# Input projections of a hybrid block: f32 products replaced by three fp32r products of split operands, q and k moved behind the recurrent heads

## The diff under test

h is split once, as it is made, into `h_hi` and `h_lo`, by all of ScalarE, VectorE and GpSimd; the plain `hT` is gone. The weights of each projection are split after they land: by ScalarE (copy to fp32r) and VectorE (subtraction). Each f32 product of the input projections becomes three fp32r products: high by high, high by low, low by high. To make room, the values v go to DRAM after their projection and come back ahead of the attention; q and k are projected after the heads instead of between their products; the raw chunks have two buffers and their parts three. Buffers of the attention and the merge move, and with them the time at which the first merge weights can be loaded.

```diff
-        keep_high, keep_low = over("keep_high", A_HG, 3072), over("keep_low", A_HG + 3072, 3072)
-        triangles = over("triangles", A_HG + 10240, 2 * P)
+        keep_high, keep_low = over("keep_high", A_QK, 3072), over("keep_low", A_QK + 3072, 3072)
+        triangles = over("triangles", A_W + 2048, 2 * P)
+        tokw_high = {"i": over("tok_w_high_i", A_HG, 4096), "v": over("tok_w_high_v", A_HG + 8192, 4096)}
+        tokw_low = {"i": over("tok_w_low_i", A_HG + 4096, 4096), "v": over("tok_w_low_v", A_QK + 4096, 4096)}
+        chunk_high, chunk_low = ([over(f"chunk_w_{nm}{r}", A, 1024) for r, A in enumerate(at)] for nm, at in
+                                 (("high", (A_W + 1024, A_QK + 4096, A_QK + 6144)),
+                                  ("low", (A_W + 2048, A_QK + 5120, A_QK + 7168))))
...
-        hT = part(A_HT, KD, T)
+        x_square = part(A_HT, TT, D)
         xt = part(A_O, TT, D)
         ada_w = [part(A_HG + 4096 * q, KD, BANK) if q < 3 else part(A_VI, KD, BANK) for q in range(4)]
-        qT, kT = part(A_QK, PAIRS, T), part(A_QK + 4096, PAIRS, T)
-        tok_w = {"i": part(A_QK, KD, BANK), "v": part(A_QK + 4096, KD, BANK)}
-        tok_out = {"v": part(A_VI, TT, BANK), "i": part(A_VI + 4096, TT, BANK)}
-        vtok, itok = tok_out["v"], tok_out["i"]
-        chunk_w = [part(A_W + 1024 * r, KD, P) for r in range(4)]
+        qT, kT = part(A_HG, PAIRS, T), part(A_HG + 4096, PAIRS, T)
+        tok_w = {"i": part(A_QK + 4096, KD, BANK), "v": part(A_W, KD, BANK)}
+        tok_out = {"v": part(A_O, TT, BANK), "i": part(A_QK, TT, BANK)}
+        vtok, itok = part(A_HG + 8192, TT, BANK), tok_out["i"]
+        tw_hi, tw_lo = ({nm: part(0, KD, BANK, of=w[nm]) for nm in ("i", "v")} for w in (tokw_high, tokw_low))
+        chunk_w = [part(A_W + 3072 * r, KD, P) for r in range(2)]
+        cw_hi, cw_lo = ([part(0, KD, P, of=w) for w in ring] for ring in (chunk_high, chunk_low))
...
+            for t in range(TT // 2):
+                job("pt", "i", TT // 2 * half + t)
         for t in range(TT):
-            job("pt", "i", t)
+            job("pt", "v", t)
         chunks, pend = [], []
 
         def proj(kind, cc, half):
@@ -294,43 +309,37 @@
                     job(*pend.pop(0))
 
 
-        spare = [("pt", "v", t) for t in range(TT)] + [(kind, cc, half) for kind in ("sq", "sk")
-                                                       for cc in range(PAIRS) for half in range(2)]
-
-        def fill(count):
-            for _ in range(count):
-                if spare:
-                    f = spare.pop(0)
-                    if f[0] == "pt":
-                        job(*f)
-                    else:
-                        proj(*f)
-
-        def hgmm(h, after_kv, after_oh, after_on):
+        spare = [(kind, cc, half) for kind in ("sq", "sk") for cc in range(PAIRS) for half in range(2)]
+
+        def hgmm(h, between_kv, between_oh):
+
             for q4 in range(2):
                 job("ktr", h, q4)
-            fill(1)
             job("sc", h)
+            proj(*between_kv)
             for g4 in range(4):
                 job("kv", h, g4)
-            fill(after_kv)
+            proj(*between_oh)
             for half in range(2):
                 job("oh", h, half)
-            fill(after_oh)
             for half in range(2):
                 job("on", h, half)
-            fill(after_on)
 
         for h in range(HEADS_HG):
-            for kind in ("f", "q"):
-                for half in range(2):
-                    proj(kind, h, half)
-            if h >= 1:
-                hgmm(h - 1, 2, 1, 1)
-            for half in range(2):
-                proj("g", h, half)
-        fill(3)
-        hgmm(HEADS_HG - 1, 2, 1, len(spare))
+            proj("f", h, 0)
+            proj("f", h, 1)
+            proj("q", h, 0)
+            if h == 0:
+                proj("q", h, 1)
+                proj("g", h, 0)
+            else:
+                hgmm(h - 1, ("q", h, 1), ("g", h, 0))
+            proj("g", h, 1)
+        for _ in range(3):
+            proj(*spare.pop(0))
...
+            sp.wait_ge(tw_lo_ready, 8)
             for n, (kind, cc) in enumerate(chunks):
-                if n >= 4:
-                    wait_filled(sp, "pj", *chunks[n - 4], 1)
+                if n >= 2:
+                    sp.wait_ge(cw_lo_ready, n - 1)
                 c0 = col[kind] + P * cc
-                sp.dma_start(chunk_w[n % 4], w_in_v[:, :, c0:c0 + P]).then_inc(chunk_in[n % 4], 16)
+                sp.dma_start(chunk_w[n % 2], w_in_v[:, :, c0:c0 + P]).then_inc(chunk_in[n % 2], 16)
+                if n == 1:
+                    for t in range(TT):
+                        wait_emptied(sp, where["pt", "v", t])
+                        sp.dma_start(v_d[P * t:P * t + P, :], tok_out["v"][:, t, :]).then_inc(v_out, 16)
+            sp.wait_ge(hg_done, HEADS_HG)
+            sp.wait_ge(v_out, 16 * TT)
+            sp.dma_start(vtok, v_d.rearrange("(t p) n -> p t n", p=P)).then_inc(v_in, 16)
...
+            load_merge(0, ("gs", "bs"))
             sp.wait_ge(p_ready, NS)
             wait_filled(sp, "o", NS - 1)
+            load_merge(0, ("gh", "bh"))
...
-                        pe.wait_ge(tokw_in[which], 16)
-                    if t == 0 and which == "i":
-                        wait_emptied(pe, where["tr1", KD - 1, 1])
-                        wait_emptied(pe, where["tr1", KD - 2, 1])
+                        pe.wait_ge(tw_lo_ready, 4 if which == "i" else 8)
+                    if which == "i" and t % (TT // 2) == 0:
+                        done = 1 + t // (TT // 2)
+                        pe.wait_ge(h_hi_ready, KD * done)
+                        pe.wait_ge(h_lo_dve, KD // 2 * done)
+                        pe.wait_ge(h_lo_pool, KD // 2 * done)
+                    rows = slice(P * t, P * t + P)
                     for k in range(KD):
-                        last = mm(pb[:, :], hT[:, k, P * t:P * t + P], tok_w[which][:, k, :], k == 0, k == KD - 1)
+                        mm(pb[:, :], h_hi[:, k, rows], tw_hi[which][:, k, :], k == 0, False)
+                        mm(pb[:, :], h_hi[:, k, rows], tw_lo[which][:, k, :], False, False)
+                        last = mm(pb[:, :], h_lo[:, k, rows], tw_hi[which][:, k, :], False, k == KD - 1)
                 elif kind == "pj":
                     _, which, cc, half = j
                     ci = chunk_at[which, cc]
-                    pe.wait_ge(chunk_in[ci % 4], 16 * (ci // 4 + 1))
+                    pe.wait_ge(cw_lo_ready, ci + 1)
+                    cols = slice(BANK * half, BANK * half + BANK)
                     for k in range(KD):
-                        last = mm(pb[:, :], chunk_w[ci % 4][:, k, :], hT[:, k, BANK * half:BANK * (half + 1)],
-                                  k == 0, k == KD - 1)
+                        mm(pb[:, :], cw_hi[ci % 3][:, k, :], h_hi[:, k, cols], k == 0, False)
+                        mm(pb[:, :], cw_hi[ci % 3][:, k, :], h_lo[:, k, cols], False, False)
+                        last = mm(pb[:, :], cw_lo[ci % 3][:, k, :], h_hi[:, k, cols], False, k == KD - 1)
...
+                        pe.wait_ge(v_in, 16)
...
+            def tok_w_high(which, done):
+
+                act.wait_ge(tokw_in[which], 16)
+                act.wait_ge(ada_slice, 4 * KD)
+                for q in range(4):
+                    ks = slice(2 * q, 2 * q + 2)
+                    act.copy(tw_hi[which][:, ks, :], tok_w[which][:, ks, :]).then_inc(tw_hi_ready, 1)
+
+            def chunk_w_high(ci):
+
+                act.wait_ge(chunk_in[ci % 2], 16 * (ci // 2 + 1))
+                if ci >= 3:
+                    wait_filled(act, "pj", *chunks[ci - 3], 1)
+                act.copy(cw_hi[ci % 3], chunk_w[ci % 2]).then_inc(cw_hi_ready, 1)
...
-                        act.copy(h_hi[:, k, :], hT[:, k, :]).then_inc(h_hi_ready, 1)
+                if j == ("pt", "i", 0):
+                    tok_w_high("i", 0)
+                    tok_w_high("v", 4)
+                if j == ("pt", "v", 4):
+                    chunk_w_high(0)
+                if kind == "pj" and j[3] == 0:
+                    ci = chunk_at[j[1], j[2]]
+                    if ci == 0:
+                        wait_filled(act, "pt", "v", TT - 1)
+                        chunk_w_high(1)
+                    if ci + 2 < len(chunks):
+                        chunk_w_high(ci + 2)
...
+                        if u >= 4:
+                            act.wait_ge(h_lo_pool, u // 2 - 1)
+                        A(h_raw[u % 4], pb[:, :], ACT.Identity, bias=sh1[:, k:k + 1],
+                          scale=s1[:, k:k + 1]).then_inc(act_evac, 1)
+                    wait_emptied(act, n)
+                    act.copy(h_hi[:, k, BANK * half:BANK * half + BANK], h_raw[u % 4]).then_inc(h_hi_ready, 1)
...
+                        act.wait_ge(hg_done, HEADS_HG if which == "sk" and cc >= 2 else HEADS_HG - 1)
...
+            def chunk_w_low(ci):
+
+                dve.wait_ge(cw_hi_ready, ci + 1)
```

(147 more changed lines are left out.)

## The computation

```python
h = rms_norm(x, norm1_g[l]) * (1 + scale1) + shift1
proj = h @ w_in[l]
sb_q, sb_k, sb_v, hg_f, hg_i, hg_q, hg_g, g_sb, g_hg = jnp.split(proj, splits, axis=-1)
q = rms_norm(heads(sb_q, SB_HEADS), sb_q_norm_g[l])
k = rms_norm(heads(sb_k, SB_HEADS), sb_k_norm_g[l])
o_sb = stick_breaking_attention(q, k, heads(sb_v, SB_HEADS))
o_hg = hgrn2_chunkwise(heads(hg_q, HG_HEADS), heads(hg_f, HG_HEADS), heads(hg_i, HG_HEADS),
                       heads(hg_g, HG_HEADS), lower_bounds[l].reshape(HG_HEADS, HG_HEAD_DIM), hg_norm_g[l])
merged = (jax.nn.sigmoid(g_sb) * (o_sb @ w_branch_sb[l])
          + jax.nn.sigmoid(g_hg) * (o_hg @ w_branch_hg[l]))
x = x + gate1 * (merged @ w_out[l])
# then a second norm, a router, a shared expert and 64 routed experts
```

## Where the time went without the edit

| quantity | value |
|---|---|
| device time, median of 3 runs | 2678.21 us (2676.38 to 2678.81) |
| the profiled execution's own time | 2676.58 us |
| its span | 2674.6 us |
| TensorE (PE) busy | 2498.4 us (93%) |
| VectorE (DVE) busy | 1619.0 us (61%) |
| ScalarE (ACT) busy | 1042.1 us (39%) |
| GpSimd (POOL) busy | 673.4 us (25%) |
| granted TensorE clock, mean | 0.965 |

### Its profile

How to read it: one execution, slowest core, us unless ns; L and a number is a source line. 1 busy time by engine, 2 the same in 40 slices (tenths; PEclk the granted TensorE clock), 3 DMA queues, 4 the chain that set the end, 5 groups by cost and what they waited for, 6 DMA issues and landing times.

```text
span 2674.6 us, 32215 instructions
## 1 busy us (share of the span) xinstructions
PE 2498.4 (93%) x9360; PEld 1585.5 (59%) x9360; DVE 1619.0 (61%) x2237; ACT 1042.1 (39%) x1424; POOL 673.4 (25%) x736
## 2 busy tenths in 40 slices
PE   3999999988889998899759999999999999999998
PEld 3445545534456666355347777777777777777775
DVE  6022143578943332236447878778787787877876
ACT  3022132358841110111035455554545545455553
POOL 0000000037721010111733333333333333333332
PEclk9998898889999999998979999999999999999999
DMA  8010010010023331500449997899989766755565
GB/s 285 8 32 8 16 32 16 16 32 1 1 83 106 95 110 47 201 32 24 158 131 281 274 263 189 221 298 315 264 245 270 185 148 173 206 135 140 127 175 143
DMA packets 242279, 366.88 MB, mean 137 GB/s; under 512 B 22000, under 2 KB 189936, under 8 KB 234544
## 3 DMA queue, kind: packets, MB, share of 16 engines
q1 hardware_dynamic: 203360, 265.63, 29.7%
q0 software_dynamic: 38864, 100.52, 18.6%
HBM read 539.94 MB, written 75.69 MB: 230 GB/s over the span
## 4 chain that ended last, share of the span: by engine, by line
PE 82%; DVE 5%; ACT 5%; POOL 3%; issue 3%; DMA 2%; SPq 0%; POOLq 0%; DVEq 0%; ACTq 0%
PE ps L585 76%; PE ps L778 4%; ACT tmp L852 3%; POOL slot_table L1611 3%; DMA region<-in_w_ada 1%; ACT region L852 1%; PE ps L795 1%; DVE tmp L1105 1%; DVE gate_parts L1312 1%; DMA region<-in_w_out 1%; DVE sqx L1291 0%; DVE h_low L1307 0%; PE ps L736 0%; POOL keep_low L1578 0%; DVE tmp L1065 0%
## 5 line engine op out<-in xcount | busy, mean ns | idle before, releaser
L585 PE MATMUL ps<-region 128*128 128x512 f32 (+9 forms) x3496 | 1342.8, 556 | 48.4 <-ACT region L852 14.6
L585 PEld LDWEIGHTS ps<-region 128*128 128x128 f32 (+2 forms) x3496 | 581.1, 192 | 678.7 <-issue 596.7
L585 PE MATMUL ps<-gate_up_parts,rows_high 128*128 128x512 f32 x2032 | 680.0, 416 | 3.0 <-DVE rows_low L1486 3.0
L1495 DVE TENSOR_TENSOR gate_up_parts<-gate_up,gate_up_parts 128x1024 fp32r<-128x1024 f32 x512 | 591.4, 1217 | 1.8 <-ACT gate_up_parts L1029 1.7
L1029 ACT CAST gate_up_parts<-gate_up 128x1024 fp32r<-128x1024 f32 x512 | 498.6, 1050 | 54.3 <-DMA out_rows<-region 39.0
L585 PEld LDWEIGHTS ps<-gate_up_parts,rows_high 128*128 128x128 f32 x2032 | 382.6, 188 | 136.0 <-issue 59.8
L852 ACT ACTIVATE region<-ps 128x256 f32<-128x256 f32 (+2 forms) x179 | 76.3, 428 | 837.6 <-PE ps L585 828.9
L585 PE MATMUL ps<-gate_up_parts,rows_low 128*128 128x512 f32 x1016 | 399.0, 393 | 0.0
L1645 POOL DMA_INDIRECT out_rows<-region,tmp x127 | 227.9, 1795 | 387.7 <-DVE region L1479 296.6
L1479 DVE SCALAR_TENSOR_TENSOR region<-ps,tmp,region 128x512 f32<-128x512 f32 x254 | 190.7, 751 | 170.8 <-PE ps L585 170.8
L585 PEld LDWEIGHTS ps<-gate_up_parts,rows_low 128*128 128x128 f32 x1016 | 191.0, 188 | 41.5
(11 more groups left out here) (217 smaller groups left out, 1833.8 us busy)
## 6 DMA issues: line engine op xcount, KB each, us to landing
gate_up<-in_w_e_gate SPq DMA_DIRECT2D x128, 1024.0 KB
gate_up<-in_w_e_up SPq DMA_DIRECT2D x128, 1024.0 KB
region<-in_w_e_down SPq DMA_DIRECT2D x127, 1024.0 KB
region<-in_w_in SPq DMA_DIRECT2D x36, 512.0 KB, 4.3
region<-in_w_ada SPq DMA_DIRECT2D x64, 256.0 KB, 2.7
region<-in_w_ada SPq DMA_DIRECT2D x4, 2048.0 KB, 16.5
region<-in_x SPq DMA_DIRECT2D x16, 512.0 KB, 14.9
out_rows<-region SPq DMA_DIRECT2D x9, 512.0 KB, 2.7
```

The costliest lines, as they stand in the source:

```text
L585: return pe.matmul(o, l, r, start=start, stop=stop, skip_group_check=skip)
L1495: dve.tensor_tensor(gu_lo[b][:, ks, :], e_gu[b][:, ks, :], gu_hi[b][:, ks, :].bitcast(F32), ALU.subtract).then_inc(w_lo, 1)
```

## Forecast, written ahead of the run

The prediction took TensorE, nearly alone, to bound the kernel where the change acts. Its terms, 95 - 10 - 16 - 2 = 67 us saved, gave 2611 us as likeliest, between 2590 and 2642 us.

## Measured

New time over old: 0.9898, so faster.

| | before | after |
|---|---|---|
| device time, median | 2678.51 us (2676.38 to 2680.87, 4 runs) | 2652.57 us (2649.1 to 2653.7, 4 runs) |
| ratio | | 0.9898, 95% interval 0.9886 to 0.991 |
| span of the profiled execution | 2674.6 us | 2650.6 us |
| granted TensorE clock, mean | 0.965 | 0.955 |

A forecast was written before the change was run, and what follows sets the result against it.

The forecast's parts named there:

- That TensorE bounds these stages: Where the change acts: TensorE binds nearly alone, busy without a gap in both windows, longest waits 7.0 and 5.4 us.
- That the products save 95 us: Input projections: 448 f32 products of about 0.86 us become three fp32r products of 0.65 us, about 95 us off.
- That 10 us are lost around the first tiles: Start of projections: first tile about 6 us later behind copies and subtraction, some 4 us more at h's second half.
- That the heads lose 16 us to shorter cover: Heads: three half chunks of 5.2 us cover the chain, not four of 6.9; 2 to 3 plus 1 to 2 us a head.
- the sum took every stretch at full clock: Whole forecast: terms of 95, 10, 16 and 2 us, with no term for TensorE's clock.
- That the merge comes out even, and spill and chunk splitting hide: Merge: 5.4 us of splitting wait goes, late weights cost about the same; spill and splitting hide under 10 us a chunk.
- the last 2 us: End of the forecast sum: 2 us given back, subtracted after the 10 and 16 us, without a stated place.

## Afterwards

### Why the time fell by 26 us and not by 67

The main cause of what was measured: an input projection product costs TensorE 0.68 us as three fp32r products where it cost 0.858 us in f32, which is 80 us for 448 of them, and about 54 us of that came back. Some 21 us came back because the faster products no longer cover the work beside them. With plain f32 products put back into the changed kernel it took 2711.5 us, 59 us over the changed one; its stage of projections and heads was 58.9 us longer, which is the 80 us of pace less 13 us of idle time and 8 us of clock that only the faster products bring. The other 31 to 33 us are the price of splitting and of the new layout, and are paid with slow products too: with plain f32 products the changed kernel is 31 us slower than the kernel before with only its job order changed (2711.5 against 2680.3 us). Most of them are the items below: 18 us around the first tiles, 6 at the output weights and 6 in the experts.

**That TensorE bounds these stages, so that what a projection costs it is what it costs the kernel: right for the kernel before, too simple for the one after.** The stage shrank with the pace of the products, but by 59 us for 80 us of work, and reordering them moved the kernel by 14 us.

**That the products save 95 us (0.86 less 0.65 us a product): right in kind, too large by 15 us.** The f32 side was right. The spacing of the fp32r weight loads was taken as 0.22 us from two lines that stand 0.23 us apart (800.29 and 800.52), and three of them as 0.65 us. Over nine spacings it is 0.227 us, and three are 0.68 us: the difference is 0.178 us, 80 us for 448.

**That 10 us are lost around the first tiles: too small.** The first tile starts 7.4 us later (6 were forecast), behind the splitting of its weights. At the fifth tile, for which 4 us were forecast, 6.8 us are waited for, and 3.7 us of transposes now stand in the stream ahead of it: 18 us in all. That ScalarE's work on the v weights is the cause of the wait was tested and fell: putting it later left the wait at 6.8 us.

**That the heads lose 16 us to shorter cover: right in kind, too large, and only in part where it was put.** Idle time within the stage went from 12.4 to 30.7 us, and without the 6.8 us at the fifth tile that is 11.5 us more. The transposes of the heads wait 0.9, 3.4 and 2.9 us for the elementwise chain, which three half chunks of 5.44 us do not cover. The largest wait, 7.2 us, is that for the norm of the attention's first q chunk, behind ScalarE's part of the last chain, which two half chunks have to cover. That this term and the one before it together, 26 us forecast and 29 measured, came out close is luck: one was 8 us too small, the other 4 to 5 too large.

**The step that failed: the sum took every stretch at full clock.** It priced a gap by its length. The trace before already showed a gap of 2.2 us followed by a stretch of 3.4 us at half clock, and windows with a clock of 0.90. In the changed kernel 101 us of the stage ran at half clock instead of 70. At half speed that is worth 16 us, which the sum had at nothing. Of the 31 us more at half clock some 24 stand behind or in gaps: at the first and the fifth tile, at the transposes of two heads and at the first q norm. That gaps do this was shown for two of them by putting one half chunk of q ahead of the heads' first products, nothing else: idle time fell by 7.7 us, time at half clock by 15.4 us, the kernel by 14 us to 2638.3 us, and the transposes that ran at 0.50 ran at 1.00. Some 10 us more, less 2 at the border to the attention, stand at the small products themselves, 64 columns wide: the clock falls within them in both kernels, but for 13.7 to 17.1 us before and 17.1 to 20.5 us after (17.1 each in the second trace of the changed kernel); why longer was not tested.

**What the sum did not have at all: 6 us at the output weights and 6 us in the experts.** The first is shown: the new layout let the load of the norm's gains wait for VectorE, and the output weights stood behind it in the queue; with the two loads swapped the wait for the output weights went from 13.9 to 7.4 us and the kernel to 2645.3 us. The second was seen in every build of the changed kernel (20.4 against 20.3 us for two expert tiles) and is not explained.

**That the merge comes out even, and spill and chunk splitting hide: right.** 5.3 us for late weights replaced 5.4 us for the splitting ahead of the gates, and no wait of TensorE in the stage is ended by the spilled values or by a chunk's parts. The order by itself is free too: the kernel before with only its order changed took 2680.3 us beside 2679.0.

Forecast 95 - 10 - 16 - 2 = 67; the last 2 us have no item of their own. By the traces at the first product of the attention: 80 - 7.4 (late start) - 18.3 (idle time) - 3.7 (transposes moved in) - 15.8 (clock) = 34.8, measured 36.3; then 6 for the output weights and 6 for the experts leave 24, the difference of the spans.

### What to carry to other kernels

When the bounding engine's work is made faster, list what its slower pace used to cover, and price each chain that comes free; where the engine is TensorE, at more than the uncovered time (here 14 us for 7.7 us of gaps), because the work behind the gap can run at half clock. Price what the change adds beside the products as well, at their old pace: it was 31 us here. Read the pace of an instruction over a run of eight or more, not from two neighbouring lines: 0.65 instead of 0.68 us for three products was some 13 us here. When buffers move, look at each load's new wait and at what stands behind it in the same queue.

### What the runs showed of the hardware

At full clock fp32r products of 512 columns, each with its own weight load, start every 227 ns, and at half clock every 427 ns (66.19, 66.61, 67.04 us in the changed kernel). So an fp32r product at full clock takes 13 ns more than half of what it takes at half clock. The f32 product leaves two records, 429 ns apart at full clock (6.87 us for sixteen) and 853 ns at half clock (429.42, 430.27, 431.12 us in the kernel before). The Trainium skill, "TensorE: Matmul & The Clock Gate", section "Wait — 56ns, not 53.3ns?", gives 426.7 ns cold and 215.7 ns warm for 512 columns back to back; the trace of the fp32r products agrees with the first and is 11 ns over the second.

In the projections and heads the clock fell behind or in gaps of 2.2 to 7.2 us, and also, in every kernel of this case, 2 to 6 us after a head's run of products of 64 columns began, for most heads with no gap ahead of it. The Trainium skill, "TensorE: Matmul & The Clock Gate", section "HAM oscillation — how this bites in real kernels", tells of products that start cold behind each wait for data, with waits of about 3 to 5 us. The changed kernel agrees: its transposes run at 0.50 behind a gap of 3.4 us, and at 1.00 once one half chunk moved has filled the gap. Gaps of 2.2 and 2.9 us did it here as well.
